# Attention inside a two-block kernel: where shares, turned chunks and the last pair's blocks stand in the written-out order

### Which function is being tuned?

```
sc = einsum('bqhd,bkhd->bhqk', qi, k) * scale      # 96 components
sc = where(kpos <= qpos, sc, -inf)
p  = softmax(sc, axis=-1)
o  = einsum('bhqk,bkhd->bqhd', p, v)
```

### Which lines change?

Four edits in the code that writes the order:

1. The blocks of the last pair go 7, 6, 3, 4, 1, 0, 5, 2.
2. A turned chunk is copied by VectorE only if its group is past the last piece and its number in the group is odd. So every chunk beside scores is copied by ScalarE, and past the last piece ScalarE has the even ones, behind `E` in its list. VectorE's copies go from 56 to 17, ScalarE's from 232 to 271.
3. Where the rest of a block has fewer groups than the next block has pieces, its last values and its shares come right behind its last group.
4. The end of the phase does the last block's groups in a loop, as block 2 has two.

```diff
-        blocks = [(a, p) for a in range(PAIRS) for p in range(TOP, -1, -1)]
+        DOWN, LAST = range(TOP, -1, -1), (7, 6, 3, 4, 1, 0, 5, 2)
+        blocks = [(a, p) for a in range(PAIRS) for p in (DOWN if a < PAIRS - 1 else LAST)]
...
-                order.append(("T", a, p, c, by_vector or (n > 1 and k == len(groups(p)) - 1)))
+                order.append(("T", a, p, c, by_vector and n % 2 == 1))
...
                 if k < of_rest:
                     rest_items(prev, k, k >= pieces(p))
+                    if k == of_rest - 1 and of_rest < pieces(p):
+                        rest_end(prev)
...
-            if prev:
+            if prev and of_rest >= pieces(p):
                 rest_end(prev)
-        for k in range(len(groups(0))):
-            order.append(("O", *blocks[-2]))
+        for k in range(len(groups(blocks[-1][1]))):
+            if k == 0:
+                order.append(("O", *blocks[-2]))
             rest_items(blocks[-1], k, False)
+            pairs_of_banks.reverse()
         rest_end(blocks[-1])
```

### Where does the old version spend its time?

How to read it: one execution, slowest core, us unless ns; L and a number is a source line. 1 busy time by engine, 2 the same in 40 slices (tenths; PEclk the granted TensorE clock), 3 DMA queues, 4 the chain that set the end, 5 groups by cost and what they waited for, 6 DMA issues and landing times. The chain is left out here.

```text
span 3969.6 us, 50076 instructions
## 1 busy us (share of the span) xinstructions
PE 3730.8 (94%) x19547; PEld 1925.4 (49%) x19547; DVE 2176.8 (55%) x3611; ACT 1226.5 (31%) x2432; POOL 792.3 (20%) x714
## 2 busy tenths in 40 slices
PE   6999899999899999999999989898999898998898
PEld 3444454454577774444444434344554354554443
DVE  7688426644466666533217767523555444444578
ACT  3333132465355544511110001111231254454400
POOL 0000000000566664411214332223110000000132
PEclk8999999999999999999999999999999999999999
DMA  5122664476655445401325633321111100000233
GB/s 191 48 48 52 114 133 117 113 132 120 159 179 178 170 136 171 163 32 64 117 85 180 212 108 130 106 87 61 48 38 35 34 4 6 8 4 4 72 115 111
DMA packets 594911, 385.36 MB, mean 97 GB/s; under 512 B 414468, under 2 KB 531304, under 8 KB 591988
## 3 DMA queue, kind: packets, MB, share of 16 engines
q1 hardware_dynamic: 577811, 314.52, 28.6%
q0 software_dynamic: 10336, 42.47, 3.0%
q10 hardware_dynamic: 6528, 25.17, 1.6%
HBM read 251.28 MB, written 130.55 MB: 96 GB/s over the span
## 5 line engine op out<-in xcount | busy, mean ns | idle before, releaser
L667 PE MATMUL bank<-uT,front_W 128*128 128x512 f32 (+1 forms) x1216 | 488.2, 563 | 4.7 <-ACT front_b_ L874 4.7
L599 PE MATMUL bank<-uT,front_W 128*128 128x512 f32 (+1 forms) x896 | 363.1, 563 | 0.0
L667 PEld LDWEIGHTS bank<-uT,front_W 128*128 128x128 f32 x1216 | 232.1, 192 | 252.3 <-issue 245.9
L599 PEld LDWEIGHTS bank<-uT,front_W 128*128 128x128 f32 x896 | 169.8, 191 | 182.8 <-issue 179.5
L3446 ACT ACTIVATE attn_pT<-bank 128x512 f32<-128x512 f32 x232 | 122.8, 595 | 195.5 <-PE bank L3386 194.6
L3482 DVE TENSOR_SCALAR_CACHE_REDUCE attn_sc_odd<-bank 128x512 f32<-128x512 f32 (+2 forms) x160 | 91.5, 606 | 167.1 <-PE bank L3376 167.1
L1357 POOL TENSOR_TENSOR scan_U<-scan_U,gla_w 128x512 f32<-128x512 f32 x144 | 146.9, 1041 | 168.4 <-DVE scan_U L1545 168.4
L1768 PE MATMUL bank<-gates_T,gates_S 128*128 128x512 f32 x384 | 172.7, 592 | 1.3 <-POOL uT L1730 1.3
L3373 PE MATMUL bank<-attn_kT,attn_qT 64*128 64x512 f32 (+3 forms) x640 | 151.0, 572 | 8.7 <-DVE attn_sc_odd L3482 6.3
L3398 PE MATMUL bank<-attn_pT,uT 128*64 128x256 f32 (+1 forms) x1152 | 139.2, 376 | 11.9 <-DVE attn_pT L3503 10.0
L1347 POOL TENSOR_TENSOR front_work<-front_work,eGl 128x512 f32<-128x512 f32 x144 | 146.9, 1041 | 10.6 <-DVE front_work L1564 4.3
(11 more groups left out here) (570 smaller groups left out, 7267.2 us busy)
## 6 DMA issues: line engine op xcount, KB each, us to landing
merge_gates<-gates_r ACTq DMA_DIRECT2D x16, 1024.0 KB, 4.0
uT<-merge_gates SPq DMA_DIRECT2D x16, 1024.0 KB, 10.7
gla_asks_keys_values<-front_a SPq DMA_DIRECT2D x14, 1152.0 KB, 10.8
front_W<-in_w_in SPq DMA_DIRECT2D x28, 512.0 KB, 10.6
uT<-in_w_in SPq DMA_DIRECT2D x13, 1024.0 KB, 5.3
scan_dq<-delta_qkv SPq DMA_DIRECT2D x16, 768.0 KB, 6.2
front_work<-gla_asks_keys_values SPq DMA_DIRECT2D x16, 768.0 KB, 7.0
front_work<-delta_qkv SPq DMA_DIRECT2D x16, 768.0 KB, 6.0
```

The source lines that it names most:

```text
L599: m = pe.matmul(bank[:, conv_bank(f, b), 0:n], W[:, f % 2, k, :], uT[:, k, t0:t0 + n], start=(k == 0), stop=(k == KT - 1))
L667: mm = pe.matmul(bank[:, b, 0:n], W[:, s, k, :], uT[:, k, t0:t0 + n], start=(k == 0), stop=(k == KT - 1))
```

### How fast was the old version?

| | |
|---|---|
| median of 3 runs | 3968.17 us (3967.4 to 3969.49) |
| profiled execution | 3971.36 us |
| its span, first to last instruction | 3969.6 us |
| TensorE busy | 3730.8 us, 94% |
| VectorE busy | 2176.8 us, 55% |
| ScalarE busy | 1226.5 us, 31% |
| attention, from the first projection to the last output | about 3142 to 3751 us of the span |

### What happened to the run time?

Run time went up by 1.0%.

The changed kernel takes 4009.38 us (4007.1 to 4011.79, 4 runs) against 3968.83 (4 runs) for the kernel before: +40.6 us, a ratio of 1.0101 with a 95% interval of 1.0085 to 1.0117. The forecast was 4009, +41. Its profiled execution took 4007.1 us, the quickest of the four, with a span of 4005.4, 35.8 longer than before. I go by that span where I read the trace, and by the medians where I compare kernels.

What follows compares the result with a forecast made beforehand. The prediction took TensorE, busy 94% of the span, to bound the kernel. Its terms, 15.0 + 6.3 + 5.7 + 10.6 + 3.4, made +41 us, so 4009 us against the median, with a range of 3988 to 4022.

Steps and rivals of the forecast that it cites:

- Copies past the last piece: Pairs 0 to 2: copies behind exponentials on ScalarE make TensorE wait 3.68 us beside block 5, 1.98 beside block 3.
- Copies beside scores: Pairs 0 to 2: +0.78 us at block 7, -0.28 twice at blocks 5 and 3, -0.9 at block 1.
- Shares: Three joins, shares behind block 0's only group: +1.86 us at the new place, +0.25 at the join, +6.3 in all.
- Clock: Lower granted clock behind the new 3.68 us waits: 1.9 us each, three times +5.7; 0 behind the 1.98 us wait.
- Last pair: New block order: waits of 14.4 us against 3.8, +10.6, and +3.4 for the clock behind two long waits.
- The two long waits: In the last pair, turns wait for exponentials: about 3.3 us behind block 4, 4.2 behind block 5.
- the term for the clock, 3.4: In the last pair, the first pair's loss of 1.7 us for each of the waits of 3.3 and 4.2.
- Sum: Whole kernel: 15.0 + 6.3 + 5.7 + 10.6 + 3.4 = +41 us, 4009 against the median.
- faster: Even copies past the last piece don't wait behind block 5's exponentials; about 3960 us, chance 0.03.
- Mild: Waits of 3.7 us don't lower the clock and joins run at 13.2 us; +24 to +28, 3994, chance 0.15.
- No change: Last pair and 3.68 us waits half as large and the clock holds; result falls toward +8 us, chance 0.04.
- Worse: Last pair stays at the 1.2 GHz level for most of blocks 4 to 5; +60 us, 4028, chance 0.06.

Runs made afterwards that it cites:

- vector_past: The changed kernel with all turned chunks past the last piece copied by VectorE again; 3982.95 us, ratio 1.0028 to the kernel before.
- exp_behind: The changed kernel with a block's exponentials moved behind the last copies of the rest where groups lie past the last piece; 3987.31 us, ratio 1.0037 to the kernel before.
- scalar_all: The changed kernel with all 288 turned chunks copied by ScalarE, none by VectorE; 4010.41 us, ratio 1.0095 to the kernel before.
- only_shares: The kernel before with only the shares moved behind a short block's last group; 3978.41 us, ratio 1.0015.
- late_rest: better_copies with block 0's two chunks (turns, copies, values) beside block 7's last piece instead of its first; 3959.15 us, ratio 0.9964 to the kernel before.
- better_copies: The kernel before with ScalarE copying the last chunks beside scores in all blocks but block 7; 3964.86 us, ratio 0.9981.
- only_copies: The kernel before with the new copies' rule alone, block order and shares as before; 3997.11 us, ratio 1.006.

### Why was the prediction right, step by step?

- **Copies past the last piece.** 3.68 and 1.98 us were forecast, 3.68 and 1.96 measured, three times each, and vector_past, exp_behind and scalar_all show from three sides that the place behind the exponentials is the cause. The wait is printed as 3.49, which is what the row calls idle; from product to product it is 3.68. This step carried the forecast.
- **Copies beside scores.** +0.78 at block 7 was 0.76 (7.77 against 7.01 us to block 6's first turn), though the printed wait, 1.74, is above the 1.3 to 1.6 that was named. -0.28 twice and -0.9 at block 1: from block 1's first values to block 7's scores it takes 2.67 us now (3306.84 to 3309.51) and took 3.84 (3298.77 to 3302.61), so -1.2. The prediction put this down to VectorE's two copies ahead of the reciprocal; in the kernel before the value products themselves waited for these copies, the longest of the 17 waits of the earlier trace rows:

```profile
3301.37 0.87 PE L3398 MATMUL bank<-attn_pT,uT 128*64 128x256 f32 x8 [1.52 <-DVE attn_pT L3503]
```

- **Shares.** +1.86 at the new place was 1.65, +0.25 at the join was +0.5; together 2.1 forecast and 2.2 measured, and only_shares gave 6.3 for three. That block 7's exponentials don't let the turn come before 10.0 us was right. It is half of the account: they cap the gain at the 1.5 us that the prediction kept for the range, and the lower clock behind them takes it back, as it does in the first pair, whose row the prediction took. late_rest adds that TensorE has room there for other work; none of its turns at a join is printed as waiting for exponentials, so it doesn't show the cap a second time.
- **Clock.** 1.9 us behind each 3.68 us wait was 1.7. Behind the 1.98 us wait I put nothing. In the second and third pair that held; in the first the clock fell there too, and from the values to the turn it took 5.86 us (3274.76 to 3280.62) against 4.23 in the third (3595.40 to 3599.63). So a pair without its join came out 7.6, 6.0 and 6.2 longer where 6.9 was forecast: right on average, and the 1.6 of that one place is the scatter.
- **Last pair.** The stretch grew by 12.8 where the terms (2.1 + 10.6 + 3.4) make 16.1. The two long waits were right: 6.68 us from the rotated products to the turn (3.4 of work + 3.3) and 8.45 (8.3 forecast). Too large was the term for the clock, 3.4: the turns behind took 2.60 and 2.30 instead of about 2.0 to 2.2, under 1 us in all. So this term is the one that the runs show mis-sized. The lower clock fell into time in which TensorE would have waited anyway, and was over when the exponentials were done.
- **Sum.** In the profiled pair of executions it is 35.8 against 41 forecast, and the 5 us too many are 3.3 in the last pair and 1.7 in the third, where the join of the kernel before had been the slow one of its three (15.43). By the medians it is 40.6. The profiled execution of the changed kernel was the quickest of four, so the agreement to half a microsecond is luck; the error of the method is rather 5 us.

The Trainium skill's price for a throttled stretch (TensorE: Matmul & The Clock Gate, glossary: throttled time times the missing share) was set against the rows in the prediction. The trace doesn't bear it out here. The second join is throttled by 15.07 x 0.34 = 5.1 us by that rule, but is only 1.9 longer than the 13.17 that the prediction worked out for a join at full clock. In the whole phase the time at 1.2 GHz grew by 34.2 us, which would be 17 us; the clock's part that can be found in the rows is, as an estimate, 3 x 1.7 behind the long waits, some 2.5 in the last pair and the first, and 0.5 at each join, some 9. Taken so, the rule also counts throttled time in which the slower work only fills a wait that was there anyway, as in the joins and the last pair.

The rival "faster" named its deciding point, the copy of chunk 12 against the end of block 5's exponentials; the row at 3232.62 settles it. Its reason, that VectorE's copies can be moved to the freer engine, is not wrong: better_copies does it at the places where nothing long stands ahead, and gains 7 us. "Mild" is out by the clock, which fell behind all three 3.68 us waits, and by joins of 15.2 us instead of 13.2. "No change" is out by the waits themselves. "Worse" did not come either: over 3720 to 3785 the granted clock is 0.95. The stated range, 3988 to 4022, begins at +20 and so also covers "mild", while the chance of 0.72 was given for +30 to +54.

What stays open: why vector_past and exp_behind came back by 7 us each more than the terms give in the medians, when their profiled executions are nearer (26.1 against 23, 20.0 against 18). The changed kernel itself was timed on another chip, and its four runs spread over 4.7 us. scalar_all gives a hint: it was 38.3 over the kernel before on its own chip with a phase 1.4 longer than the changed kernel's, which would put the changed kernel at about +37 there, an estimate that closes half of the gap. In the same way the median of only_copies is +25.0, while the attention phase of its profiled execution is 30.0 longer. No run was made that would settle it.

### What carries over to other kernels?

Before a short instruction moves to another in-order engine, look at what stands ahead of it there at that moment, not at the busy share: 0.6 us of copying behind 6 us of exponentials stopped TensorE for 3.7 us, while the same copies ahead of them cost 1.4 us at the next turn, and 17 more copies behind them cost 1.4 us in the whole kernel. A wait in front of the bounding engine is worth only what the next late thing leaves of it: work out when that one is due (here 10.0 us behind the last rotated products, so 1.5 us to win and not 4.5), and what the clock does behind it, before counting the wait as gain. If the slack can't be removed, put work into it that now stands elsewhere.

### What did the runs show of the hardware?

TensorE's clock fell to 1.2 GHz behind every single wait of 3.49 us: three in the changed kernel, four in only_copies, three in scalar_all. Behind the waits of 1.78 us it fell in one of three, two of four and one of three, with the same instructions before them; the waits of 1.5 us in the kernel before had none. So a wait below 2 us can cost the clock or not, and equal pairs differ by up to 1.6 us for that reason. At the joins without the shares the lower clock was granted (0.66 over 15 us) though no printed wait was longer than 1.9 us; the turns and first values there took 5.1 us instead of 3.15.
